# A decoder layer on eight cores: earlier head load, slots in order of release, and a residual in 16 pieces

## What was changed

Six things, all in order and place of work; the arithmetic stays. On even cores the first chunk of the second gated group is 512 columns instead of 363. In the convolution's LayerNorm the squares' matmuls get 2 us more of filler ahead of them, and on even cores head 0 is loaded before the second group's variance, behind the convolution's own buffers alone. ScalarE's fence for the early load of the mixed activations moves to the first instruction that needs it. The extra buffers of the input chunks for the output projection lie in the slot that was released longest ago, not in slot 3, and the first chunks are loaded earlier. The slots of gate and up are taken in order of release. The residual is loaded in 16 pieces of two chunks in place of 4 of eight: eight pieces one at a time over 16 gate and up blocks, after the first hidden loads, and eight at the start of down. Small scratch tiles of the last LayerNorm also lie elsewhere; the other lines left out are the same change for other sizes.

```diff
+    gch = lambda g: [(0, 512)] + splits(CCW - GC - 512, 512) if g == 1 and not kind else gchunks
...
-            yield ("until", P.ready([CVb[g]], [SQb[x]], "act"))
+            yield ("until", P.ready([CVb[g]], [SQb[x]], "act") + 2.0)
...
         yield None
+        if not kind:
+            att_fence[0] = P.old(CCb + A2b + SGb + CVSb)
+            head_load(0)
         var(1)
...
             if n0:
                 k0 = mpos(14)
+                if early[1]:
+                    P.fence(("act",), early[1])
+                    early[1] = None
                 P.op("act", lambda e: e.activation(out=HB[0][:, k0:k0 + 2, self.q0:self.q0 + n0], in_=view[:, :, 0:n0], func=AF.Copy),
...
-        P.fence(("act",), P.old(set0))
+        early[1] = P.old(set0)
...
+    def x_load(XR, XRb, d, gi):
+        y, t0 = d % NXP, XO + gi * G
+        P.dma("sp", [lambda e: e.dma_start(out=XR[y][:, :], in_=xres_src[:, d, t0:t0 + G])], reads=[], writes=[XRb[y]], owner=XRb[y], nbytes=512 * G,
+              extra=x3[0] if 2 <= d < NXP and gi == 0 else [])
...
     def wo_pre():
+        order = ringsl.ids[ringsl.i % 4:] + ringsl.ids[:ringsl.i % 4]
+        xs = order.pop(0)
+        ringsl.ids, ringsl.i = order, 0
+        x3[0] = P.old(SLh[xs])
+        x3.append(xs)
+        XRESP.extend(M.at(f"xresp{2 + i}", [128, G], F32, SLOT0 + xs * 8192 + (4 * G + 31) // 32 * 32 * i)[0] for i in range(NXP - 2))
+        assert (4 * G + 31) // 32 * 32 * (NXP - 2) <= 8192
+        for d in range(NXP - 1):
+            x_load(XRESP, XRESPb, d, 0)
         mix_load(1, 0, RTb + STGb + VSTb + [COSPb if kind else COSb])
-        ringsl.ids = [i for i in ringsl.ids[ringsl.i % 4:] + ringsl.ids[:ringsl.i % 4] if i != 3]
-        ringsl.i = 0
-        x3[0] = P.old(SLh[3])
...
-    ringsl.ids = list(range(4))
+    ringsl.ids = [ringsl.ids[(ringsl.i + k) % 5] for k in range(5)]
+    ringsl.ids.remove(4)
+    ringsl.i = 0
     GU(0, [0])
...
     def res_load(q):
-        d0 = 8 * q
-        old = ACCb if q < 2 else HBb[0] + HBb[1]
-        P.dma("sp", [lambda e: e.dma_start(out=YA[:, d0:d0 + 8, :], in_=rsd[d0:d0 + 8, :, 0:T].rearrange("c p t -> p c t"))],
-              reads=[RSD[gi][dc] for gi in range(2) for dc in range(d0, d0 + 8)], writes=YAb[d0:d0 + 8] + old, owner=YD[q], nbytes=8 * 512 * T)
+        d0 = 2 * q
+        P.dma("sp", [lambda e: e.dma_start(out=YA[:, d0:d0 + 2, :], in_=rsd[d0:d0 + 2, :, 0:T].rearrange("c p t -> p c t"))],
+              reads=[RSD[gi][dc] for gi in range(2) for dc in range(d0, d0 + 2)], writes=YAb[d0:d0 + 2], owner=YD[q], nbytes=1024 * T, extra=ytok)
 
     for fb in range(NP1, NFB):
         GU(fb, [0, 1])
         if fb == NP1 + 2:
-            res_load(0)
-            res_load(1)
+            ytok = P.old(ACCb)
             hid_load(0)
             hid_load(1)
-    res_load(2)
-    res_load(3)
+        if NP1 + 3 <= fb < NP1 + 19 and (fb - NP1) % 2:
+            res_load((fb - NP1 - 3) // 2)
+    ytok = P.old(HBb[0] + HBb[1])
+    for q in range(8, 16):
+        res_load(q)
```

More of the change, by code:

```diff
@@ L581, in vpanel @@
                   reads=[VSTb[y]], writes=[d], owner=VSTb[y], nbytes=rows * 512)
-    GX = 32 if kind else 0
+    GX = XO - 32 if kind else 0
     GC = 0 if kind else 32
     gchunks = splits(CCW - GC, 0)
+    gch = lambda g: [(0, 512)] + splits(CCW - GC - 512, 512) if g == 1 and not kind else gchunks
     CVD = [P.buf(f"cvd{g}") for g in range(16)]
@@ L623, in glu @@
             slots = (load_slot(W_A + g, ringgl), load_slot(W_G + g, ringgl))
-        for ci, (c0, n) in enumerate(gchunks):
+        for ci, (c0, n) in enumerate(gch(g)):
             if ci in done:
@@ L662, in build_variant @@
     for g, ci, jg, ja in js:
-        c0, n = gchunks[ci]
+        c0, n = gch(g)[ci]
         glu_evac(g, c0, n, ja.bank, jg.bank)
@@ L839, in build_variant @@
     XRESP = [p2.new(f"xresp{i}", [128, G], F32) for i in range(2)]
-    XRESP += [M.at(f"xresp{2 + i}", [128, G], F32, SLOT0 + 3 * 8192 + 4 * G * i)[0] for i in range(NXP - 2)]
-    assert 4 * G * (NXP - 2) <= 8192
     NEP, NP_ = 7, 3
@@ L1087, in otout @@
                       reads=[MSTb[z]], writes=[MTA[h]], owner=MSTb[z], nbytes=512 * T)
-    early = [False]
+    early = [False, None]
     def mix_early():
-        P.fence(("act",), P.old(set0))
+        early[1] = P.old(set0)
         P.dma("sp", [lambda e, q=q: e.dma_start(out=HB[0][:, mpos(q):mpos(q) + 7, :], in_=mts[q:q + 7, :, 0:G].rearrange("c p t -> p c t")) for q in (0, 7)],
@@ L1208, in wo_half @@
             if mode != "second":
[L1209 to L1212, removed]
+                if dc + NXP - 2 < 32 and (dc or mode == "memory"):
+                    for d in (range(NXP - 1) if dc == 0 else (dc + NXP - 2,)):
+                        x_load(XR, XRb, d, gi)
             elif gi:
@@ L1359, in build_variant @@
         pass
-    ringsl.ids = [ringsl.ids[(ringsl.i + k) % 3] for k in range(3)] + [3, 4]
+    ringsl.ids = [ringsl.ids[(ringsl.i + k) % 3] for k in range(3)] + [x3[1], 4]
     ringsl.i = 0
@@ L1394, in build_variant @@
         SLh[4][h].readers += snap3
-        SLh[3][h].readers += [t for b in XRESPb for t in [b.writer] + b.readers]
+        SLh[x3[1]][h].readers += [t for b in XRESPb for t in [b.writer] + b.readers]
     UN = Units([[i] for i in range(8)] if NCH == 1 else [[2 * i, 2 * i + 1] for i in range(4)])
@@ L1528, in build_variant @@
     HRb = [P.buf(f"hr{i}", dma=True) for i in range(2)]
-    YD = [P.buf(f"yd{q}", dma=True) for q in range(4)]
+    YD = [P.buf(f"yd{q}", dma=True) for q in range(16)]
     bview = lambda ap: ap.rearrange("p (c w) -> p c w", c=NB)
@@ L1582, in build_variant @@
     HY, _ = M.at("hy", [128, KY, G], BF16, HR0 + KX * G * 2)
-    LT, _ = M.at("t2l", [128, G], F32, HR0 + KL * G * 2)
-    SV2, _ = M.at("sv2", [128, G], F32, HR0 + G * 4)
-    assert KL * G * 2 + G * 4 <= 2 * HRB and 8 * G <= KX * G * 2 <= HRB and RS0 + KL * G * 2 <= SLOT0 + 8 * 8192
+    SV2, _ = M.at("sv2", [128, G], F32, HR0)
+    assert KL * G * 2 <= 2 * HRB and 4 * G <= KX * G * 2 <= HRB and RS0 + KL * G * 2 <= SLOT0 + 8 * 8192
     HFAb, HXb, HYb = (P.buf("hf", dma=True) for _ in range(3))
@@ L1604, in build_variant @@
         SU2, x0_ = M.at("su2", [128, G], F32, x0_)
+        LT, x0_ = M.at("t2l", [128, G], F32, x0_)
     else:
         SU2, e0 = M.at("su2", [128, G], F32, e0)
+        LT, e0 = M.at("t2l", [128, G], F32, e0)
     assert e0 <= SLOT0 + 4 * 8192
@@ L1613, in build_variant @@
     x0_ = RS0
-    SCX = [M.at(f"t2x{i}", [128, G], F32, RS0 + KL * G * 2 - 4 * G * (i + 1))[0] for i in range(2)]
-    while x0_ + KY * 256 <= RS0 + KL * G * 2 - 8 * G:
+    SCX = [M.at(f"t2x{i}", [128, G], F32, (RS0 + KL * G * 2 - (4 * G + 31) // 32 * 32 * (i + 1)) // 32 * 32)[0] for i in range(2)]
+    while x0_ + KY * 256 <= RS0 + KL * G * 2 - 8 * G - 96:
         w, x0_ = M.at(f"wp2{len(WP2)}", [128, KY * 128], BF16, x0_)
```

## The program it belongs to

```python
# x (4, 2048, 4096) f32; 8 differential heads of 2 x 128, 16 conv groups of 128 channels, D_FF = 11008
proj = einsum('bsd,dn->bsn', x, w_in)                  # q | k | v | conv-GLU
q, k = partial_rotary(q), partial_rotary(k)            # first 32 of each 128 dims
o = (softmax(q1 k1^T) - lam * softmax(q2 k2^T)) @ v    # causal, per head
attn_out = rms_norm(o, subln_g) * (1 - lambda_init)
c = a * sigmoid(gate)                                  # GLU
c = causal_depthwise_conv(c, 31 taps) + conv_b
c = silu(layer_norm(c, conv_ln_g, conv_ln_b))          # over 2048 channels
mix = concat([attn_out, c]) @ w_o
h = layer_norm(alpha * x + mix, ln1_g, ln1_b)
hid = silu(h @ w_gate) * (h @ w_up)
y = layer_norm(alpha * h + hid @ w_down, ln2_g, ln2_b)
```

## Baseline

| | |
|---|---|
| time, median of 3 runs | 5886.4 us |
| profiled execution, its own time | 5884.08 us |
| its span (core 0, the slowest) | 5882.5 us |
| spans of even cores 0, 2, 4, 6 | 5882.5, 5878.1, 5871.5, 5882.0 us |
| spans of odd cores 1, 3, 5, 7 | 5843.2, 5848.5, 5841.2, 5846.3 us |
| TensorE busy, core 0 | 5694.3 us (97%) |
| VectorE, ScalarE, GpSimd busy | 2377.1, 810.6, 660.8 us |
| mean granted TensorE clock, core 0 | 0.988 |

### Profiler output for the unedited kernel

The page is one execution under the profiler, slowest core; times in us unless marked ns, Lnnn a source line. Parts: engine busy times, 40 slices in busy tenths (PEclk is TensorE's granted clock), DMA queues, the critical chain, the costliest instruction groups (busy, mean ns, idle before and its releaser), DMA issues.

```text
span 5882.5 us, 112313 instructions; the slowest of 8 cores (5841.2 to 5882.5 us)
## 1 busy us (share of the span) xinstructions
PE 5694.3 (97%) x46984; PEld 4568.9 (78%) x46984; DVE 2377.1 (40%) x2787; ACT 810.6 (14%) x1856; POOL 660.8 (11%) x1044
## 2 busy tenths in 40 slices
PE   6999998999999899999999999999999999999995
PEld 4666665677788788788888888888888888888884
DVE  5999984626554310000000000000001666666647
ACT  0000014636423310000000000000000000000015
POOL 1000000000111110000000000000000000000076
PEclk9999999999999999999999999999999999999997
DMA  9443435445999896544444444444445544544466
GB/s 169 78 84 79 90 83 124 90 90 135 195 188 219 173 181 143 94 82 82 82 82 81 78 80 82 81 82 82 79 80 115 120 95 88 95 86 95 92 98 181
DMA packets 265310, 636.71 MB, mean 108 GB/s; under 512 B 27872, under 2 KB 103648, under 8 KB 264800
## 3 DMA queue, kind: packets, MB, share of 16 engines
q0 software_dynamic: 133664, 455.80, 45.7%
q1 hardware_dynamic: 101696, 144.65, 7.8%
q10 hardware_dynamic: 29440, 28.98, 1.5%
HBM read 998.98 MB, written 86.07 MB: 184 GB/s over the span
## 4 chain that ended last, share of the span: by engine, by line
PE 92%; DMA 3%; DVE 1%; issue 1%; ACT 1%; POOL 0%; SPq 0%; another core or an unknown queue 0%; ACTq 0%; DVEq 0%; POOLq 0%
PE ps L1486 42%; PE ps L468 19%; PE ps L1567 18%; PE ps L1465 4%; PE ps L1229 4%; PE ps L1738 2%; DMA mts<-alms 1%; PE ps L1030 1%; PE ps L918 1%; DMA axt<-xto 1%; PE ps L1792 1%; DMA ahr<-hsd 0%; PE ps L999 0%; DVE aya L1683 0%; DMA aya<-rsd 0%
## 5 line engine op out<-in xcount | busy, mean ns | idle before, releaser
L1486 PE MATMUL ps<-ahb,asl 128*128 128x272 bf16 x22016 | 2556.9, 279 | 24.3 <-DMA asl<-wst 10.0
L1486 PEld LDWEIGHTS ps<-ahb,asl 128*128 128x128 bf16 x22016 | 2156.6, 98 | 424.6 <-issue 25.6
L1490 DVE TENSOR_TENSOR ahid<-asqc,ps 128x544 bf16<-128x544 f32 x172 | 123.9, 721 | 2403.0 <-PE ps L1486 2351.4
L1567 PE MATMUL ps<-ahr,asl 128*128 128x272 bf16 x9216 | 1068.5, 279 | 1.3 <-DVE ahid L1490 1.1
L468 PE MATMUL ps<-axt,asl 128*128 128x363 bf16 (+1 forms) x6144 | 974.0, 320 | 60.2 <-DMA axt<-xto 45.0
L1567 PEld LDWEIGHTS ps<-ahr,asl 128*128 128x128 bf16 x9216 | 901.3, 98 | 168.5 <-issue 2.9
L333 POOL DMA_DIRECT2D asl<-wst x808 | 428.6, 535 | 5104.0 <-PE ps L1486 2370.8
L468 PEld LDWEIGHTS ps<-axt,asl 128*128 128x128 bf16 x6144 | 600.8, 98 | 411.5 <-issue 75.4
L1573 DVE TENSOR_TENSOR aya<-aya,ps 128x1088 f32<-128x1088 f32 x576 | 741.6, 1288 | 328.6 <-PE ps L1567 328.6
L609 DVE SCALAR_TENSOR_TENSOR ap1a<-ap1cc,acst,ap1a 128x1088 f32<-128x1088 f32 x464 | 626.5, 1350 | 44.0 <-DVE ap1a L609 0.9
L1489 ACT ACTIVATE asqc<-ps 128x544 f32<-128x544 f32 x172 | 107.4, 625 | 2337.5 <-PE ps L1486 2311.1
(11 more groups left out here) (156 smaller groups left out, 2277.4 us busy)
## 6 DMA issues: line engine op xcount, KB each, us to landing
asl<-wst POOLq DMA_DIRECT2D x808, 512.0 KB, 7.4
hsd<-ahid SPq DMA_DIRECT2D x172, 136.0 KB, 5.8
ahr<-hsd SPq DMA_DIRECT2D x72, 272.0 KB, 6.1
awp<-wst POOLq DMA_DIRECT2D x58, 320.0 KB, 5.9
aya<-rsd SPq DMA_DIRECT2D x4, 4352.0 KB, 24.2
yt<-aya SPq DMA_DIRECT2D x64, 272.0 KB, 2.2
axt<-xto POOLq DMA_DIRECT2D x16, 544.0 KB, 42.5
axres<-xto SPq DMA_DIRECT2D x32, 272.0 KB, 8.7
```

The lines of the kernel that those rows point to most:

```text
L1486: ins = e.matmul(u.mm(c), lhsT=SL[s][:, kc * 128:(kc + 1) * 128], rhs=HB[gi][:, kc, c * CW:(c + 1) * CW], start=(kc == 0), stop=(kc == 31))
L1490: P.op("dve", lambda e, x=x, uu=uu: e.tensor_tensor(out=GV(HID[x]), in0=GV(SQC[x]), in1=uu.ap, op=ALU.mult), reads=[SQCb[x]] + uu.bufs, wr ...
L1567: ins = e.matmul(BK[banks[c]][:, 0:CW], lhsT=SL[s][:, (dcl * KS + fi) * 128:(dcl * KS + fi + 1) * 128], rhs=HR[sp % 2][:, fi, c * CW:(c + ...
```

## A guess before measuring

Matmul work on the even cores bounds nearly every stage; only the 188 us in which TensorE stands, with the low clock after pauses, can move. 12 + 11 + 10 + 4 + 4 = 41 us off 5886.4 gives 5845 us, 8 in 10 between 5832 and 5866.

## Timing with the edit

Run time stayed within half a per cent, down by 0.42%.

The changed kernel takes 0.9958 of the time before (95% interval 0.9941 to 0.9975): about 5862 us (0.9958 x 5886.4), with single executions at 5859.09 and 5866.61 us. So it gained some 25 us where 41 were forecast. The even cores end at 5854.7 us after (10 spans), and before at 5880.4 us (30 spans, taken beside the experiments).

The account below looks back on a forecast made before the run.

Parts of the forecast that it names:

- Gate and up slots in order of release: First gate load after the output projection: taking the oldest free slot removes a 10.0 us TensorE wait and slow matmuls, 12 us.
- Residual in pieces behind the hidden loads: SyncE queue at gate and up: small pieces hold up no hidden stores, saving 9 us and some 2 of low clock, 11.
- Head 0 loaded early: Start of attention: of 13.4 us of waits for the first and a later head's keys, the 9.9 us one goes, 10.
- Filler ahead of the squares: Squares' matmuls of the convolution's LayerNorm: 2 us more filler takes perhaps 4 of 9.0 us of waits.
- the head load would delay those stores: LayerNorm's stores on the same queue: with filler missing at attention's end, the strongest way to slower, losing 55 us, giving 5900.
- The wider first chunk: Group 1's first chunk: 149 columns, in 64 matmuls, move into a start that waits for x for 45.0 us, 4 us.
- The slots of the input chunks: Output projection: the earlier input chunks were counted as nothing.
- The odd cores: They share the gate and up slot and residual terms and should end lower, so they don't cap the time.
- the first two terms: Gate and up slots in order, 12 us, and the residual in small pieces behind the hidden loads, 11 us.
- the later fence: ScalarE's fence, moved later: counted as nothing.

## Looking back

### Why the prediction was right about the direction and too generous by 16 us

41 us were forecast and some 25 came. The main cause of the gain is two waits of TensorE taken out late in the kernel: 8.9 to 10.0 us for the first gate weights, and 7.7 to 9.2 us behind the stores of the hidden activations, each with the low clock after it. With the ordered slots and the residual in pieces kept, and the four edits ahead of attention's end undone (wide chunk, filler, head load, later fence), the kernel took 5861.7 to 5864.7 us, 0.9959 of the time before; the whole change took 0.9958.

- **Gate and up slots in order of release, forecast 12 us: right.** The first gate matmul moved 9.8 us forward against attention's end (mean of four even cores), and the first block took 14.99 us instead of 17.20 us, with no wait ahead of it: the granted clock of the 65 us around it is 0.95 in place of 0.89. The wait of 8.9 to 10.0 us is gone on all even cores.
- **Residual in pieces behind the hidden loads, forecast 11 us: right.** From the first gate to the first down matmul the even cores gain 12.4 us, of which 2.2 belong to the first gate block's clock. The two terms together are 22.2 us, where 23 were forecast.
- **Head 0 loaded early, forecast 10 us: the step that failed.** The prediction took the 9.9 us wait for the first head's keys as time that ends when the keys come early. Behind it stood a second wait of the same stretch: the first exponentials need ScalarE and VectorE, and these are held by the end of the LayerNorm, its stores out of two buffers and the fence that waits for the last store. With the keys early, TensorE stood 11.0 to 13.1 us for the exponentials. With the early load alone taken out again that wait was 1.8 to 3.1 us, and waits for the keys and for a staging buffer of ScalarE came back; the three together were 8.3 to 10.5 us there, 11.5 to 13.5 us under the whole change and 7.2 to 14.2 us before, so only core 0 was any better off for the early load than before. The even cores ended 3.8 us sooner without it, not quite two standard errors. The generator that places filler knows no fence. While the keys came late by its own clock, it put projections between the last norm and the first scores; with early keys it put none there, and 40 of their matmuls behind the first scores. Telling it of a delay of 12 us at the fence, so that 24 more stood in the gap, cut the wait to 7.0 and 7.6 us on the two cores traced, from 11.5 and 12.2, and brought the even cores 7.3 us. The 9.9 us were also the worst core's: the first head's keys cost 4.5 us on core 2, 2.3 on core 4 and 0.9 on core 6.
- **Filler ahead of the squares, forecast 4 us: not seen.** Without it the even cores ended 1.5 us later, within the scatter. It did shorten the waits for the squares, by 2.6 us on average, but the weight loads moved with it, the LayerNorm's last stores landed later beside them, and the wait for the first exponentials was 2.6 us longer. The prediction feared that the head load would delay those stores; without the head load the LayerNorm took as long from its second variance to its last norm (45.7 to 48.4 us, against 46.2 to 48.4 with it), and without the filler 41.7 to 42.1.
- **The wider first chunk, forecast 4 us: mis-sized.** The first pass took 1.9 us longer on core 0, for 2.9 us more of matmul time, so 1 us was gained in the wait for x: 44.0 us of waits are left of 45.0. The longest single wait, some 27 us, comes before any matmul could run. VectorE's taps begin 2.0 us later on that core, and the last one ends 6.5 to 10.6 us later on the even cores, since six rotary instructions that wait for matmuls stand among the taps of the last channel group.
- **The slots of the input chunks, forecast nothing: they count, by a detour.** With the ordered gate and up slots and the residual in pieces alone in the kernel before, slot 0 was the last in use at the end of down. The last part of down waited 7.6 us on core 0 for weights that go there, and 10.2 us were lost in all. The new place of the input chunks turns the order so that this does not happen.
- **The odd cores, said to share the first two terms: wrong, and without effect on the time.** With the four edits ahead of attention's end undone they ended at 5852.7 us on average, where they were at 5851.9 before: the gate weights still kept core 1 waiting (12.3 us before, 11.6 under the whole change). Under the whole change they end at 5844.7 us, at most at 5851.4, so even cores at the forecast 5845 us would have met them. What they gained points to the later fence, which was also counted at nothing. The longest wait of TensorE for ScalarE in their attention was 16.0 to 18.4 us before and 10.2 to 12.6 us under the whole change. With the old fence and without the filler it was 15.5 to 18.8 us; with the filler alone taken out it was at most 11.6 us.

The range reached from 5832 to 5866 us and holds the result near its upper end: the two late terms were sized rightly, and the edits ahead of attention's end gave about 0 to 3 us on the even cores where 18 were summed. That the sum still landed in the range is the width of the range, not a right account of that front part.

What stays open is what the late last tap costs. It stayed late without the filler and without the head load, and was on time when all front edits were undone, which leaves the wide chunk as the reason for the rotary instructions ahead of it; that chunk was not undone alone. Since other matmul work fills TensorE there, the price is not known.

### What to carry to other kernels

Before a wait is booked as a gain, look for what the next instruction after it needs: where a second engine is late for its own reasons, an early load only moves the wait, and if filler is placed by a model that does not see a fence, the moved wait can be longer. A wait on the busiest engine counts in full when nothing else of that stretch is late (gate weights, a queue full of large loads), and it is sized on all the cores that set the end, not on the worst. Filler that is moved forward moves its weight loads too, and a short store beside them can land later. In a ring of buffers, an order set in one place decides which buffer is busy last thousands of microseconds later.

### What was not expected of the hardware

A small store takes far longer while weight loads are in flight. The issues of core 2 in the changed kernel (count, KB each, median us from issue to landing), 940 to 953 us, without a weight load:

```profile
mts<-alms SPq DMA_DIRECT2D x9, 136.0 KB, 1.7
```

and 954 to 980 us, with six:

```profile
asl<-wst POOLq DMA_DIRECT2D x6, 512.0 KB, 7.7
mts<-alms SPq DMA_DIRECT2D x7, 136.0 KB, 7.3
```

The store of 136 KB took 7.3 us instead of 1.7, about as long as the load beside it, though it is issued on another queue. The Trainium skill (DMA: Bandwidth & Descriptors, section "Queues, rings and completion order") says that each DMA engine takes turns between the queues that have work, a packet at a time; the trace agrees as far as two queues slow each other, and no run here measured the turns.

After a wait the matmuls run slower for a while. With the ordered slots and the residual in pieces alone, after 7.62 us of idle time, 28 matmuls took 5.87 us at a granted clock of 0.56, near the lower of the two levels (1.2 of 2.4 GHz), and 28 of the same shape a little later took 3.41 us at 1.00. In the kernel before, the 128 matmuls after the 10.00 us wait for gate weights took 17.20 us at 0.87, and the next 128 took 14.99 us at 1.00. That is what makes a wait of 10 us cost 12.
